# One stream of split 512-column weight pieces for every dense product of a two-layer hybrid trunk

## The chip, the cores and the metric

The kernel runs on one core of a Trainium2 chip. The metric is the device time of one execution in microseconds (us). TensorE is called PE here (its weight loads PEld), VectorE DVE, ScalarE ACT, GpSimd POOL; SyncE (SP) issues most of the transfers.

## The reference, cut to what matters

The model has two layers over 256 latent and 256 context tokens of width 1024; layer 1 updates the latent tokens only, so a row count N is 512 in layer 0 and 256 in layer 1. All data are fp32.

```
mod = silu(c) @ ada_w + ada_b                      # 1024 x 6144, shift, scale, gate
h   = modulate(rms_norm(x, norm1_g), mod[0], mod[1])
qa, ka, va, uh, qw, kw, vw, gts = split(h @ w_in)  # 1024 x 5888
ya = attention(qa, k, v); yw = window_attention(qw, kw, vw); yh = hyena(uh)
m  = sum_b sigmoid(gts[b]) * (y[b] @ w_branch[b])  # three branches, 512 x 1024 each
x  = x + mod[2] * (m @ w_out)                      # 1024 x 1024
t  = modulate(rms_norm(x, norm2_g), mod[3], mod[4])
x  = x + mod[5] * moe(t)                           # 16 experts, w1 w3 1024 x 512, w2 512 x 1024, two per token
```

## The kernel before, in words

Each layer runs through the same stages: the modulation product (ADA) and the Hyena filter; norm and transposes (N1); the input projections QA, KV, QW and U; attention; the Fourier steps (DFT, INV); branch products (BR) and gate products (GATE); the output product (OUT); norm, router; 16 experts; the sum of the two expert rows of each token. Every engine runs its own list, written by hand, and waits on semaphores of the others; `link` marks each step of an engine and waits for it.

Weights come through `ring`, three slots of 2 MB, one load per 512 columns, issued by SP in a fixed order (`weight_loads`); a load waits until the last product that used its slot is done. PSUM has eight banks; `plan_fills` gives each product its bank and its number in it.

A product of fp32 operands (`product`, L1587) goes from `ring` as it is. GATE and the experts split instead: a weight piece is copied by ACT to fp32r (its high part, L986), POOL subtracts that from the original for the low part (L810; in the experts DVE does, L1484), and `three` (L1815) adds high*high, low*high and high*low, each a matmul of its own. The transposed input `HT`, which DVE makes from the N1 transposes (L1119), is split the same way just ahead of the gates (L973 ACT, L804 POOL). QA, KV, QW, U, BR and OUT are plain. The heads' norms go ACT square (L878), DVE sum (L1137), POOL power (L793), DVE scale and rotate (L1165 to L1192). `GATE_GROUPS` has six groups of 512 columns, GATE alternates with BR.

Experts read rows gathered by an index table (`gather_tokens`, L771) and store C rows each, C being 112 or 96 (`store_outputs`, L778). Empty places of the table point at row 0. At the end two rows per token are gathered back (L836).

Of the kernel before, what the change touches and what calls it, by code (L numbers as in the profile page):

```python
# [25 lines left out]
F32 = mybir.dt.float32  # L26
# [83 lines left out]
ALLB = tuple(range(8))  # L110
CAP = (112, 96)
# [3 lines left out]
FAR = 16384.0  # L115
FILTER_BANKS = tuple(range(6))
# [15 lines left out]
def plan_fills():  # L132
# [11 lines left out]
    for l in range(LAYERS):  # L144
# [19 lines left out]
        for t in range(T):  # L164
            add((l, "QA", t), ALLB)
        for t in range(TT):
            add((l, "KV", t), ALLB)
        for t in range(T):
            add((l, "QAT", t), ALLB)
        for t in range(T):  # L170
            add((l, "QW", t), ALLB)
        for t in range(TT):
            add((l, "KVT", t), ALLB)
        for c in range(12):
            add((l, "U", c), ALLB)
        for t in range(T):
            add((l, "QWT", t), ALLB)
# [23 lines left out]
        for t in range(T):  # L201
            for half in range(2):
                add((l, "OUT", half, t), ALLB)
# [44 lines left out]

def build(nc, x, c, ctx_in, c_ctx, ada_w, ada_b, norm1_g, norm2_g, w_in, qk_g, hy_short_w, hy_short_b, hy_f_w1,
# [11 lines left out]
    with ExitStack() as stack:  # L261
# [9 lines left out]
        X = sb("X", [P, TT, D])  # L271
        HT = sb("HT", [P, KD, TT * P])
        ring = sb("ring", [P, SLOTS, SLOT])
        with nc.sbuf_tensor("R1", [P, 12 * 512], F32) as R1:
            pass
        rows_r = stack.enter_context(nc.sbuf_tensor("rows_r", [P, 12 * 512], F32R))
        R2 = sb("R2", [P, TT * D])
# [23 lines left out]
        CR = sb("CR", [16, P])  # L301
# [20 lines left out]
        TOKI = stack.enter_context(nc.sbuf_tensor("TOKI", [P, TT], I32))  # L322
        SIDX = stack.enter_context(nc.sbuf_tensor("SIDX", [P, 2, TT], I32))
        GIDX = stack.enter_context(nc.sbuf_tensor("GIDX", [P, 2, TT], I32))
        IDX = stack.enter_context(nc.sbuf_tensor("IDX", [P, NEXP], I32))
        ZERO = stack.enter_context(nc.sbuf_tensor("ZERO", [P, NEXP], I32))
# [3 lines left out]

        xrows = [nc.dram_tensor(f"xrows{l}", (P * tiles_of(l), D), F32, kind="Internal").ap() for l in range(LAYERS)]
        yrows = [nc.dram_tensor(f"yrows{l}", (NEXP * CAP[l], D), F32, kind="Internal").ap() for l in range(LAYERS)]
        table = [nc.dram_tensor(f"table{l}", (SPILL + 2 * TT * P, 1), I32, kind="Internal").ap()
# [45 lines left out]
        HTP, GW = [], []  # L379
        for l in range(LAYERS):  # L380
            n = KD * P * tiles_of(l)
            HTP.append([parts_r[:, p * n:(p + 1) * n].rearrange("p (k n) -> p k n", k=KD) for p in range(2)])
            room = [parts_r[:, 2 * n + 2 * CHUNK * i:2 * n + 2 * CHUNK * (i + 1)]
                    for i in range((PARTS_COLS - 2 * n) // (2 * CHUNK))] + [YA_r[:, :]]
            GW.append([a.rearrange("p (a n) -> p a n", a=2) for a in room])
# [13 lines left out]
        params_loaded = sem("params_loaded")  # L399
        x_loaded = sem("x_loaded")  # L400
# [43 lines left out]
        gate_used = sem("gate_used")  # L444
        chunk_high = sem("chunk_high")
# [121 lines left out]
        def gate_chunk(l, i, k):  # L567

            n = (len(GATE_GROUPS) * l + i) * KD + k
            b, g = GATE_GROUPS[i]  # L570
            return n, GW[l][(i * KD + k) % len(GW[l])], slot((l, "GATE", b, g))[:, CHUNK * k:CHUNK * k + CHUNK]
# [7 lines left out]
        def residual_no(l, half, t):  # L579
            return (0 if l == 0 else 2 * T0) + 2 * t + half  # L580
# [29 lines left out]
        def _(sp):  # L610
# [18 lines left out]
            def expert_source(l, what, e):  # L629
                w = {"W1": exp_w1, "W3": exp_w3, "W2": exp_w2}[what]  # L630
                return w[l, e].rearrange("(k p) n -> p k n", p=P)
# [10 lines left out]
            for l in range(LAYERS):  # L642
# [29 lines left out]
                def load_expert(what, e):  # L672
                    i = e if isinstance(e, int) else 2
                    kk = FE if what == "W2" else KD
                    sp.dma_start(slot((l, what, i)).rearrange("p (k n) -> p k n", k=kk), expert_source(l, what, e)) \
                        .then_inc(slot_loaded[slot_of((l, what, i))], 16)

                for what, e in (("W1", 0), ("W3", 0), ("W1", 1)):
# [43 lines left out]
        def _(pool):  # L722
# [5 lines left out]
            late = [  # L728
# [1326 lines left out]
```

## Time and profile before

| | us |
|---|---|
| median of 3 runs | 1938.06 (1929.45 to 1949.65) |
| profiled execution, its own time | 1943.15 |
| profiled execution, span | 1941.1 |
| PE busy | 1684.5 (87%) |
| DVE busy | 993.3 (51%) |
| ACT busy | 766.8 (40%) |
| POOL busy | 310.7 (16%) |
| mean DMA rate | 190 GB/s |

Busy shares are means over stages that have different limits. The chain of work that ended last is 54% PE, 20% DMA and 14% DVE.

### The profile page before, as it was taken

To read this page: it belongs to the slowest core of one execution; us is meant where nothing else is said; L and a number is where in the kernel's file an instruction comes from. 1 tells how busy PE (TensorE), PEld (TensorE's weight loads), DVE (VectorE), ACT (ScalarE), POOL (GpSimd) and SP (SyncE) were. 2 spreads that over 40 slices of the span, in tenths; PEclk is the share of its full clock that TensorE was granted. 3 is DMA by queue.
4 is the path that set the end of the run, shared out by engine and by line. 5 is a ranking of instruction groups with operands and counts; after the bars stand their busy time and mean duration, and the time that the engine had idled before them with its cause. 6 is when DMAs were issued, how large, how long until landed. Compare 5 with 4: busy or idle time off the path is not lost.

```text
span 1941.1 us, 21852 instructions
## 1 busy us (share of the span) xinstructions
PE 1684.5 (87%) x7601; PEld 1131.3 (58%) x7601; DVE 993.3 (51%) x1483; ACT 766.8 (40%) x1198; POOL 310.7 (16%) x309
## 2 busy tenths in 40 slices
PE   2989999989999996699999847999789957999994
PEld 0344446667676545466777514486589745666663
DVE  0243326873111215488888555337712155888885
ACT  0201114442222102477877502114333125787773
POOL 4012100003232201111111010200055311111111
PEclk8689999999999997799999968999989978999997
DMA  9932121000133123599999987231013536999994
GB/s 298 362 112 87 46 84 44 1 1 0 44 130 115 37 76 121 177 363 374 372 382 376 379 326 264 79 138 44 1 44 140 208 108 215 372 374 382 379 381 168
DMA packets 157264, 369.05 MB, mean 190 GB/s; under 512 B 5575, under 2 KB 10164, under 8 KB 157188
## 3 DMA queue, kind: packets, MB, share of 16 engines
q1 hardware_dynamic: 145624, 332.09, 47.4%
q0 software_dynamic: 11200, 35.93, 5.6%
q8 instruction: 48, 0.79, 0.2%
q14 instruction: 28, 0.23, 0.0%
q10 hardware_dynamic: 364, 0.03, 0.0%
HBM read 350.17 MB, written 17.85 MB: 190 GB/s over the span
## 4 chain that ended last, share of the span: by engine, by line
PE 54%; DMA 20%; DVE 14%; issue 5%; ACT 3%; SPq 1%; POOL 1%; DVEq 0%; POOLq 0%; ACTq 0%
PE bank L1587 30%; PE bank L1815 17%; DMA ring<-in_exp_w 15%; DVE parts_r L1484 2%; DMA ring<-in_ada_w 2%; DVE HT L1119 2%; PE bank L1699 2%; ACT parts_r L1015 2%; DVE rows_r L1484 2%; PE bank L1749 1%; DVE R L1324 1%; DMA R<-yrows,GIDX 1%; DVE NMX L1313 1%; PE bank L1758 1%; DMA yrows<-R 1%
## 5 line engine op out<-in xcount | busy, mean ns | idle before, releaser
L1815 PE MATMUL bank<-parts_r 128*96 128x512 f32 (+3 forms) x2496 | 570.8, 379 | 42.1 <-DVE parts_r L1484 24.8
L1815 PEld LDWEIGHTS bank<-parts_r 128*96 128x96 f32 (+2 forms) x2496 | 401.8, 178 | 170.3 <-DVE parts_r L1484 37.6
L1484 DVE TENSOR_TENSOR parts_r<-ring,parts_r 128x1024 fp32r<-128x1024 f32 x288 | 338.7, 1219 | 72.3 <-ACT parts_r L1015 72.0
L1015 ACT CAST parts_r<-ring 128x1024 fp32r<-128x1024 f32 x288 | 293.7, 1051 | 89.7 <-DMA ring<-in_exp_w 61.6
L1587 PE MATMUL bank<-ring,HT 128*128 128x512 f32 x320 | 142.2, 606 | 9.4 <-DVE HT L1119 9.4
L1815 PE MATMUL bank<-rows_r,parts_r 128*112 128x512 f32 (+1 forms) x576 | 148.4, 393 | 0.0
L1484 DVE TENSOR_TENSOR rows_r<-ring,rows_r 128x1024 fp32r<-128x1024 f32 x96 | 117.3, 1222 | 23.7 <-ACT rows_r L1015 23.6
L1587 PE MATMUL bank<-R,ring 128*128 128x512 f32 (+1 forms) x384 | 125.9, 486 | 0.0
L1587 PE MATMUL bank<-HT,ring 128*128 128x512 f32 (+1 forms) x384 | 124.2, 486 | 0.0
L771 POOL DMA_INDIRECT R<-xrows,IDX x32 | 59.1, 1845 | 383.9 <-PE bank L1897 377.4
L1815 PEld LDWEIGHTS bank<-rows_r,parts_r 128*112 128x112 f32 (+1 forms) x576 | 96.6, 168 | 36.9 <-DVE rows_r L1484 0.3
L1587 PEld LDWEIGHTS bank<-ring,HT 128*128 128x128 f32 x320 | 62.1, 195 | 86.9 <-issue 77.0
L1377 DVE TENSOR_TENSOR TMP<-TMP,bank 128x512 f32<-128x512 f32 (+1 forms) x32 | 17.8, 555 | 175.5 <-PE bank L1587 175.5
L1699 PE MATMUL bank<-ring,CC 128*32 128x512 f32 x384 | 65.6, 812 | 47.5 <-DMA ring<-in_ada_w 42.7
L810 POOL TENSOR_TENSOR parts_r<-ring,parts_r 128x512 fp32r<-128x512 f32 x64 | 82.5, 1290 | 143.4 <-ACT parts_r L986 140.6
L1587 PEld LDWEIGHTS bank<-R 128*128 128x128 f32 x640 | 78.4, 198 | 41.4 <-issue 23.2
L1587 PEld LDWEIGHTS bank<-HT,ring 128*128 128x128 f32 x384 | 72.8, 190 | 50.3 <-issue 45.4
L1015 ACT CAST rows_r<-ring 128x1024 fp32r<-128x1024 f32 x96 | 100.6, 1048 | 1.3 <-PE bank L1815 1.3
L1587 PEld LDWEIGHTS bank<-R,ring 128*128 128x128 f32 x384 | 72.4, 190 | 48.3 <-issue 43.1
L1587 PE MATMUL bank<-R 128*128 128x128 f32 x640 | 87.4, 290 | 12.3 <-DVE R L1324 12.3
L1587 PE MATMUL bank<-ring,R 128*128 128x512 f32 x192 | 83.2, 594 | 2.8 <-DVE R L1378 2.6
L1815 PE MATMUL bank<-parts_r,YA_r 128*128 128x512 f32 (+1 forms) x384 | 82.0, 363 | 0.0
(210 smaller groups left out, 1809.1 us busy)
## 6 DMA issues: line engine op xcount, KB each, us to landing
ring<-in_exp_w SPq DMA_DIRECT2D x96, 2048.0 KB, 11.9
ring<-in_ada_w SPq DMA_DIRECT2D x24, 2048.0 KB, 14.3
ring<-in_w_in SPq DMA_DIRECT2D x22, 2048.0 KB, 7.9
ring<-in_w_branch SPq DMA_DIRECT2D x6, 2048.0 KB, 8.0
ring<-in_w_out SPq DMA_DIRECT2D x4, 2048.0 KB, 8.2
yrows<-R POOLq DMA_DIRECT2D x16, 448.0 KB, 7.4
yrows<-R POOLq DMA_DIRECT2D x16, 384.0 KB, 7.1
ring<-in_w_in SPq DMA_DIRECT2D x4, 1024.0 KB, 9.9
```

What stands on the lines that cost most here:

```text
L771: pool.indirect_dma_start(out=XROW[0:C, :], out_offset=None, in_=xrows[l][:, :], in_offset=bass.IndirectOffsetOnAxis(ap=IDX[0:C, e:e + 1], ...
L810: link(nc.gpsimd.tensor_tensor(dst[:, 1, :], src, dst[:, 0, :].bitcast(F32), ALU.subtract), gate_low, n + 1)
L1015: nc.scalar.copy(WP[b][:, 0, :], src).then_inc(chunk_high, 1)
L1119: ins = ts(HT[:, k, SEQ * s:SEQ * s + SEQ], bank(key)[:, SEQ * s:SEQ * s + SEQ], AM[:, norm, k, s:s + 1], MOD[:, (24 if norm else 0) + k, ...
L1313: link(nc.vector.tensor_reduce(nm, bank(key)[:, 0:nk], AX_X, ALU.max, negate=True))
L1324: read(nc.vector.tensor_copy(PTB[:, u % 3, 0:nk], bank(key)[:, 0:nk]), key)
L1484: tt(WP[b][:, 1, :], src, WP[b][:, 0, :].bitcast(F32), ALU.subtract).then_inc(chunk_low, 1)
L1587: ins = mm(dst, a, b, start=(i == 0), stop=(i == len(pairs) - 1))
L1699: ins = mm(bank(key)[c0:c0 + 32, :], CC[:, k, :], w[:, k, :], start=(k < 4), stop=(k >= 4), tile_position=(0, c0))
L1749: full(mm(bank(key)[:, 0:nk * P], QT[rows, kind, r, t * P:(t + 1) * P], KT[rows, kind, k0 * P:(k0 + nk) * P], start=True, stop=True), key)
L1758: ins = nc.tensor.transpose(bank(key)[:, j * P:(j + 1) * P], PB[:, u % 3, j * P:(j + 1) * P], ident[:, :])
L1815: ins = mm(dst, a[p], b[q], start=(first and i == 0), stop=(last and i == 2))
```

## The change

In words, part by part:

- QA, KV, QW, U, BR and OUT use split pieces in `three` as GATE did. `Stream` lists the pieces of a layer in the order of use: 48 for the projections, with five buffers (`PROJ_W`), then 88 for BR, GATE and OUT, with six (`GATE_W`). ACT makes all high parts, POOL the low parts, save those of BR, which DVE makes.
- Projections and OUT now run with k outermost, all row tiles (or four column blocks) of a group at once, each in its own bank. QAT moves behind QW. OUT runs half by half.
- `HT` is split once, as N1 is read: ACT writes the high part `HT_r`, DVE the low part into `X_r`, the buffer of the residual X. X is loaded again from the inputs (layer 0) or from a copy `xsaved` that ACT's queue stored (layer 1).
- Branch inputs and the merged rows are split by ACT and DVE (`YP`, `MTH`, `MTL`).
- 26 of POOL's constant loads move from the start to behind the last ADA product of layer 0 (`load_rest`).
- Expert weights are loaded with row index "(p k)" in place of "(k p)": a partition reads 16 KB in one run. XROW and GM are transposed with stride 8 and 4 in place of blocks. 
- Empty table places hold 8192; gathers and the expert stores, now indirect too and sorted by token, skip them by a bounds check.

```diff
+PROJ_BUFS, GATE_BUFS = 5, 6
+PROJ_CHUNKS = 6 * KD
...
-                for k in range(KD):
-                    pool.wait_ge(ht_high, KD * l + k + 1)
-                    link(nc.gpsimd.tensor_tensor(HTP[l][1][:, k, :], HT[:, k, 0:N], HTP[l][0][:, k, :].bitcast(F32),
-                                                 ALU.subtract), ht_low, KD * l + k + 1)
...
+                if l == 0:
+                    wait_full(pool, (0, "ADA", 11))
+                    load_rest()
+                chunks = streams[l].chunks
+                for i in range(len(chunks)):
+                    if chunks[i][0][0] != "BR":
+                        pool.wait_ge(gate_high, high_no(l, i) + 1)
+                        dst = chunk_parts(l, i)
+                        link(nc.gpsimd.tensor_tensor(dst[:, 1, :], chunk_weights(l, i), dst[:, 0, :].bitcast(F32),
+                                                     ALU.subtract), gate_low, high_no(l, i) - vector_no(l, i) + 1)
+                    for what, after in (("QA", KD), ("KV", 2 * KD), ("QW", 3 * KD)):
+                        tiles = TT if what == "KV" else tiles_of(l)
+                        if i == after + AHEAD:
+                            for t in range(2):
+                                rms_heads(l, what, t)
+                        if i == after + AHEAD + 1:
+                            for t in range(2, tiles):
+                                rms_heads(l, what, t)
...
-                pool.dma_start(yrows[l].rearrange("(c e) d -> c e d", e=NEXP)[:, e, :], YROW[0:CAP[l], :]) \
+                C = CAP[l]
+                pool.indirect_dma_start(out=yrows[l][:, :],
+                                        out_offset=bass.IndirectOffsetOnAxis(ap=IDX[0:C, e, 1:2], axis=0),
+                                        in_=YROW[0:C, :], in_offset=None,
+                                        bounds_check=2 * P * tiles_of(l) - 1, oob_is_err=False) \
...
+            def token_rows(l, what, tiles):
+
+                i0 = streams[l].first[what]
+                for k in range(KD):
+                    w = chunk_parts(l, i0 + k)
+                    pe.wait_ge(ht_low, KD * l + k + 1)
+                    wait_low(pe, l, i0 + k)
+                    for t in range(tiles):
...
+                        ins = three(bank(key)[:, :], [HTP[p][:, k, t * P:(t + 1) * P] for p in range(2)],
+                                    [w[:, p, :] for p in range(2)], k == 0, k == KD - 1)
...
-                            ins = nc.tensor.transpose(bank(key)[:, q * C:(q + 1) * C], XROW[0:C, k * P:(k + 1) * P],
+                            ins = nc.tensor.transpose(bank(key)[:, q * C:(q + 1) * C], XROW[0:C, k:D:KD],
```

POOL's list around the projections of layer 0, before. HS holds the head sums, ST the row sums, R is the trace's name for a buffer that several names share.

```order
L752 DMA IF<-in_k_idft 128x4x256
L752 DMA MASK<-in_k_mask 128x2x256
...
L786 TENSOR_TENSOR ST<-ST,HALF 128x1 [waits pool_steps]
L792 TENSOR_SCALAR HS<-HS 128x8 [waits head_sums,rstd_ready]
L793 TENSOR_TENSOR HS<-HS,HALF 128x8 [waits pool_steps]
L792 TENSOR_SCALAR HS<-HS 128x8 [waits head_sums,head_rstd]
```

The same place after the change, from the power steps of the rows on; R2_r and parts_r are the five piece buffers:

```order
L844 DMA FW<-in_hy_f_w2 64x64
L904 TENSOR_TENSOR parts_r<-ring,parts_r 128x512 [waits gate_high]
L904 TENSOR_TENSOR R2_r<-ring,R2_r 128x512 [waits gate_high,gate_low] x4
L904 TENSOR_TENSOR parts_r<-ring,parts_r 128x512 [waits gate_high,gate_low]
L904 TENSOR_TENSOR R2_r<-ring,R2_r 128x512 [waits gate_high,gate_low] x4
...
L890 TENSOR_SCALAR HS<-HS 128x8 [waits head_sums,gate_low]
L891 TENSOR_TENSOR HS<-HS,HALF 128x8 [waits pool_steps]
...
L904 TENSOR_TENSOR R2_r<-ring,R2_r 128x512 [waits gate_high,head_rstd]
```

The 26 loads (L844) and the low parts (L904) now stand in one list with the head powers (L891), so a low part waits behind a head sum of DVE.

ACT's list between QW and U of layer 0, before:

```order
L882 COPY R<-bank 128x4x128 x4
L878 ACTIVATE TMP<-bank 128x512 x4
L882 COPY R<-bank 128x2x128 x4
L938 ACTIVATE R<-bank,PC 128x512 x12
L882 COPY R<-bank 128x4x128 x4
```

and after:

```order
L982 ACTIVATE TMP<-bank 128x512 x4
L986 COPY R<-bank 128x4x128 x4
L986 COPY R<-bank 128x2x128 x4
L1036 CAST R_r<-ring 128x512 x3
L1036 CAST parts_r<-ring 128x512
L1036 CAST R_r<-ring 128x512 x4
L1043 ACTIVATE R<-bank,PC 128x512 x4
L1036 CAST parts_r<-ring 128x512
```

The high parts (L1036) are threaded between the squares (L982), the copies of the transposes (L986) and the convolution starts (L1043), which now come in fours.

## Rows read from the trace of the kernel before

**Rows 1.** Stages: window, its us, busy us of five engines, granted clock, DMA share, GB/s

```profile
125.70:183.20 57.50, 57.50 (x130) 25.40 (x131) 17.80 (x42) 5.78 (x13) 12.85 (x14) 0.96 0.11 37
496.00:675.00 179.00, 179.00 (x640) 121.15 (x638) 24.99 (x34) 35.55 (x58) 49.52 (x39) 0.99 0.21 76
790.00:1108.00 318.00, 295.13 (x1362) 219.77 (x1363) 253.60 (x252) 235.81 (x286) 37.19 (x32) 0.99 0.98 355
```

**Rows 2.** Groups of instructions: line, engine, form, count | busy us, mean ns | idle before

```profile
L810 POOL TENSOR_TENSOR parts_r<-ring,parts_r 128x512 fp32r<-128x512 f32 x64 | 82.5, 1290 | 143.4 <-ACT parts_r L986 140.6
L986 ACT CAST parts_r<-ring 128x512 fp32r<-128x512 f32 x64 | 39.7, 620 | 78.3 <-PE bank L1815 76.9
L793 POOL TENSOR_TENSOR HS<-HS,HALF 128x8 f32<-128x8 f32 x20 | 32.8, 1638 | 1.7
L1165 DVE TENSOR_TENSOR TMP<-bank,HS 128x512 f32<-128x512 f32 x12 | 8.3, 691 | 1.8 <-POOL HS L793 1.4
```

**Rows 3.** Chain that ended last, in order of time: start us, us, what

```profile
213.33 82.42 PE bank L1587 x192
...
455.56 13.90 PE bank L1587 x32
...
532.98 21.77 PE bank L1815 x96
554.75 13.73 PE bank L1587 x32
...
676.56 55.22 PE bank L1587 x128
...
864.54 1.23 DVE rows_r L1484
...
1056.01 1.23 DVE rows_r L1484
...
1271.22 41.46 PE bank L1587 x192
...
1464.75 11.51 PE bank L1815 x96
...
1538.47 8.27 DMA ring<-in_w_out
...
1662.84 1.23 DVE rows_r L1484
...
1868.81 1.23 DVE rows_r L1484
```

**Rows 4.** Timeline, one of POOL's constant loads, and the end of ADA in layer 0

```profile
16.55 0.85 POOL L752 DMA_DIRECT2D IF<-in_k_idft  x1
...
107.85 1.95 PE L1670 MATMUL bank<-PICK,TMP 128*128 128x2 f32 x16
...
116.37 9.23 DVE L1119 TENSOR_SCALAR HT<-bank,AM,MOD 128x256 f32<-128x256 f32 x16 [1.28 <-PE bank L1598]
```

**Rows 5.** Timeline, DVE's last step ahead of the attention of layer 0

```profile
298.28 2.29 DVE L1297 TENSOR_TENSOR R<-R 128x2048 f32<-128x2048 f32 x1
```

**Rows 6.** Timeline, one expert: where PE and ACT stand

```profile
1031.59 1.56 PE L1815 MATMUL bank<-rows_r,parts_r 128*112 128x512 f32 x6
1031.73 2.94 ACT L1015 CAST parts_r<-ring 128x1024 fp32r<-128x1024 f32 x3 [2.58 <-DMA ring<-in_exp_w]
...
1034.09 1.66 PE L1815 MATMUL bank<-parts_r 128*112 128x512 f32 x6 [0.94 <-DVE parts_r L1484]
...
1035.59 0.93 PE L1897 MATMUL bank<-ident,R 112*128 112x112 f32 x8
```

**Rows 7.** DMA in three windows of one expert (columns as in group 1)

```profile
1005.00:1006.00 1.00, 1.00 (x7) 0.72 (x6) 1.00 (x2) 1.00 (x3) 0.00 (x0) 1.00 1.00 291
1010.00:1011.00 1.00, 1.00 (x6) 0.77 (x5) 0.92 (x1) 0.05 (x1) 0.00 (x0) 1.00 1.01 402
1018.00:1019.00 1.00, 1.00 (x6) 0.77 (x5) 1.00 (x2) 0.98 (x2) 1.00 (x1) 1.00 1.05 387
```

More of the change, by code:

```diff
@@ L200, in plan_fills @@
                 add((l, "BR", b, 4 * g + q), (q,))
-        for t in range(T):
-            for half in range(2):
+        for half in range(2):
+            for t in range(T):
                 add((l, "OUT", half, t), ALLB)
@@ L923, in _ @@
+                for i in range(1, KD + AHEAD):
+                    high(i)
                 for t in range(T):
                     head_square(l, "QA", t)
+                for i in range(KD + AHEAD, 2 * KD + AHEAD):
+                    high(i)
                 for t in range(TT):
                     head_square(l, "KV", t)
+                for i in range(2 * KD + AHEAD, 3 * KD + AHEAD):
+                    high(i)
+                for t in range(T):
+                    head_square(l, "QW", t)
@@ L987, in _ @@
+                    end = first[("GATE", b, g)] + KD + AHEAD_GATES
+                    for i in range(begin, end):
+                        high(i)
+                        if i == first[("GATE", b, g)] + 6 and j in (2, 4):
+                            wait_full(act, (l, "BR", GATE_GROUPS[j - 1][0], KD - 1))
+                            round_branch(b)
+                    begin = end
                     for ch in range(4 * g, 4 * g + 4):
@@ L1810, in _ @@
                 gate_rows(l, 0)
-                def three(dst, a, b, first, last):
-                    for i, (p, q) in enumerate(((0, 0), (1, 0), (0, 1))):
-                        ins = mm(dst, a[p], b[q], start=(first and i == 0), stop=(last and i == 2))
-                    return ins
                 def branch(b, g):
-                    wait_slot(pe, (l, "BR", b))
-                    wb = slot((l, "BR", b)).rearrange("p (k n) -> p k n", k=CH)
+                    i0 = streams[l].first[("BR", b, g)]
                     for ch in range(4 * g, 4 * g + 4):
@@ L1837, in _ @@
+                    if j:
+                        branch(b, g)
+                for half in range(2):
+                    i0 = streams[l].first[("OUT", half)]
+                    for k in range(KD):
+                        w = chunk_parts(l, i0 + k)
+                        pe.wait_ge(m_low, KD * l + k + 1)
+                        wait_low(pe, l, i0 + k)
+                        for t in range(T):
+                            key = (l, "OUT", half, t)
                             if k == 0:
```

480 lines of the change are left out of this document (319 added, 161 removed).

## The prediction, made before the changed kernel ran

> **What bounds the kernel now.** I read the windows by stage first [rows 1]. In the windows of QA and KV (125.7 to 183.2) and of gates and branches (496 to 675) PE is busy all the time at a granted clock of 0.96 to 0.99, while DVE, ACT and POOL are busy for 10% to 31% and the DMA for a fifth. The dense stages are PE's. In the experts of layer 0 PE is busy 295 of 318 us, but the DMA share is 0.98 at 355 GB/s: two near limits at once. Then the groups give the price of one instruction [rows 2], and the chain in order of time gives whole products [rows 3]. A chain row "x32" of a plain product holds 16 products, since each fp32 product leaves two records.
>
> **What a product costs.** A BR half of layer 0 is 16 plain products of 512 columns in 13.73 us, 0.858 each. A GATE group is 96 split matmuls in 21.77 us, 0.227 each, so 0.680 for the three that replace one [rows 3]. The saving is 0.178 us per product of 512 columns. In layer 1 a GATE group (256 columns) takes 11.51 us, 0.120 per matmul and 0.360 per product; a plain one is 41.46/96 = 0.432 (the U group), so 0.072 is saved [rows 3].
>
> **Layer 0, projections.** QA, KV and QW are 32 products each, U 96: 192 x 0.178 = 34.1 us less. It holds only while pieces come. A piece feeds PE for 12 x 0.227 = 2.72 us; ACT needs 0.62 and POOL 1.29 [rows 2], in the shadow of PE. But POOL's list is in order: after piece 3 of the next group come two head powers, after piece 4 two more, and the last waits for DVE. A power costs 1.9 us with its scaling, a DVE head norm about 3 (five passes of 0.43 to 0.69, the row of 0.691 is one) [rows 2]. Counted from the end of QA: ACT's four squares are done at 0.9, piece 3 is low at 2.9, two powers end at 6.9, piece 4 at 8.2, DVE has norm 0, sum 2, norm 1 and sum 3 at 12.7, the fourth power at 14.7, piece 5 at 16.0. PE wants it at 5 x 2.72 = 13.6: a stall of 2.4. The same count gives 2.8 at KV to QW (V copies delay the squares) and 3.4 at QW to U, and about 1 for U's banks, which ACT must first copy out. Sum 9.6; net -24.5.
> The start does not move much. Before, PE waits for all of DVE's 9.23 us (L1119) and starts at 125.66. Now it could start after the first k, near 119, but the 26 moved loads start on POOL when the last ADA product is done, at 107.85. They hold POOL for 0.6 to 1 us each (the row of 0.85 is one) [rows 4], overlapping a little, in all some 16 us, so the first low part comes at 125. The lighter DMA at the start (about 1 MB at 360 GB/s) gives 1 to 2.5 us back. Net -1, bounds -3 and +3.
>
> **Behind U.** The convolution of the last channel alone and the 2.29 us gate of V stood between U and attention [rows 5]. Now four channels end together: DVE has 4 x 1.55 us of passes, the 2.29, and ten small copies of the token tables (0.2 each). +4.4, in layer 1 +2.
>
> **Gates and branches, layer 0.** 96 BR products x 0.178 = 17.1 us. The split of HT and the first pieces no longer stand in the way, and the first pieces of the next GATE are made ahead; that returns the 6.4 us by which the stage, from 455.6 [rows 3] to 675.0 [rows 1], exceeds 6 x (21.77 + 13.73). DVE's low parts ahead of INV cost 0.5. After the sigmoids, which wait for the second BR block, ACT comes back 6.5 us after the end of GATE, and piece 0 of the next GATE is low at 8.9, when PE wants it at 10.9: covered by 2 us. Net -23.
>
> **OUT, layer 0.** 64 products x 0.178 = 11.4, and 1.5 us of waiting for the merged rows and the slot go, since k = 0 to 3 are ready early: -13. But the four row tiles now end together, and residual, squares and normalisation of all four follow (1.42 us a tile on DVE): +2.2. The reload of X (2 MB) lands behind the second OUT half, near 14 us, and is wanted at 21.8: nothing.
>
> **Experts.** One expert takes (1056.01 - 864.54)/10 = 19.15 us in layer 0 and (1868.81 - 1662.84)/11 = 18.72 in layer 1 [rows 3]. PE stands still for 1.1 of these: six matmuls take 6 x 0.232 = 1.39, but the six that begin at 1031.59 are followed only at 1034.09, after ACT has waited 2.58 us for the expert weights [rows 6]. The change leaves PE's and ACT's work as it is and lightens the DMA. Gathers and stores move 0.92 MB of 7.2 per expert in layer 0; with 1024 tokens' rows in 1792 places 43% of that is empty, in layer 1 two thirds. The rate falls to 291 GB/s in the window where such rows are in flight, against 387 without, and 402 where most rows in flight are 4 KB long [rows 7]. The 16 KB runs should be at least as fast. So PE becomes the bound, at 18.05 and 17.75 us, with DVE at 17.1 close below. -1.1 x 14 = -15.4 and -0.97 x 14 = -13.6.
> A row first: eight of the expert's transposes take 0.93 us, 0.116 each, four more the same [rows 6]; no row of PE shows a stationary operand read with a stride. The Trainium skill (SBUF - State Buffer, Door 1: The DMA port swizzle) says SBUF reads in lines of 16 bytes and that an access that crosses to a new line pays; the new strides of 32 and 16 bytes cross at each element. By that page the transposes would be slower, which is the second rival below; by the row they cost what they cost now. I take the row's price, since they are 12 of 84 matmuls, and keep a doubling for the range.
>
> **Layer 1.** N1 to the end of QA: PE may start when k = 0 is split, 7 us earlier, but ACT's order gives piece 1 only after all eight high parts of the input, and POOL then makes a piece per 1.3 us; QA ends 6 earlier. KV gains 5.6 (32 x 0.178). QW loses: a piece feeds PE for 1.36 only, and the four KV powers stand in POOL's list: +9.4 of stall against 2.8 gained. U gains 6.9, less 4 for waits on POOL and on banks, and 2 us of transposes and waits ahead of QW go. The stage: -6 - 5.6 + 6.6 - 3 - 2 = -10. GATE and BR: 96 x 0.072 = 6.9, and 10 for the split and first pieces that no longer wait (120.6 us against 6 x 18.4 now), less 2 of new waits (ACT and POOL behind the sigmoids need 6.05 against BR's 5.76 us): -15. OUT: 32 x 0.178 = 5.7 and most of the DMA wait: the second half's load of 8.27 us [rows 3] is now behind the first half's 10.9 us; this nets -6 with +0.8 for the joint end. The store of X for reloading is issued some 15 us ahead of its wait: 0.
> POOL and DVE now work side by side. The row of POOL's 1290 ns [rows 2] was taken where DVE was busy for 14% [rows 1]. The Trainium skill (SBUF - State Buffer) says that a DVE step with two SBUF inputs and a GpSimd step that reads SBUF exclude each other. By it the projections of layer 1 would lose another 5 to 10 us; by the row, none.
>
> **Sum.** Layer 0: -1 - 24.5 + 4.4 - 23 - 13 + 2.2 - 15.4 = -70.3. Layer 1: -10 + 2 - 15 - 6 - 13.6 = -42.6. Together -113, from the profiled execution's 1943: 1830 us. From the median, 1938, it would be 1825; the profile lies 0.3% above, and I stay with 1830.
>
> **Rivals.**
> 1. The experts keep their pace, because the empty rows still move, or another engine (DVE, 17.1 us of work) sets it. For it: DVE and ACT alternate in the same rows. Against: PE's only long gap comes from the DMA. +29: 1859.
> 2. The slower side. Strided weight loads of the transposes, in PE's list in the experts' loop. For it: nothing in the trace shows such a load. With a factor f it costs 12 x 0.116 x (f - 1) x 32 = 44.5 x (f - 1), since PE is the bound: f = 2 gives 1875, and from f = 3.5 the kernel is slower than before; f = 5 gives 2008.
> 3. POOL falls behind in the projections, since its list mixes powers, loads and low parts and DVE may hold it up. For it: its margin in layer 1 is 1.29 of 1.36. Against: 2.72 in layer 0. Stalls of 20 double: with 5 to 10 more, 1857.
> 4. That the products save nothing, as three matmuls with three weight loads take as long as a plain one: 0.178 x 352 + 0.072 x 192 = 76.5 us less gain, 1907. Against: the GATE rows show such matmuls at 0.227 with two kinds of buffers.
>
> **Chances.** Forecast 0.55 (own range 1805 to 1848); rival 1 0.15; rival 2 with f near 2 0.13, with f over 3.5 0.03; rival 3 0.12; rival 4 0.02. A change of less than about 1% can't be told from none here. Faster by over 1%: 0.95, within 1% 0.02, slower 0.03. The range of 1803 to 1880 takes in the cases at 1857, 1859 and 1875; what is left out is f above 2, rivals that come together, and a better result than the bounds.
>
> **What would show it.** QA to U of layer 0 in some 147 us, with PE waits on POOL (low parts) of 2 to 4 us after QA, KV and QW; the first low part near 124; GATE plus BR groups of 32.7 and 17.3 us; OUT in 43.6 and 22; experts at 18.0 and 17.7 us with no PE wait that leads to the DMA; and transposes of an expert still in 0.93 us. I would be wrong if the transposes are longer, if ACT still waits on expert weights, or if the waits on POOL exceed 20 us in sum.

## The result, and the profile after

The changed kernel takes 1883.6 us (median of 4 runs, 1881.8 to 1884.7) against 1941.1 of the kernel before on the same chip: a ratio of 0.971, 95% interval 0.965 to 0.976. It gained 57 us where 113 were forecast, and the time lies 3.6 us above the range. The profiled execution has a span of 1882.9 us, 58.2 under the 1941.1 of before.

First the stages of after, by windows; the columns are those of [rows 1]: from the first product of QA to the first scores in layer 0, gates and branches, 13 experts of layer 0, and the projections of layer 1.

```profile
120.30:279.60 159.30, 144.56 (x616) 117.25 (x616) 55.94 (x95) 51.57 (x87) 81.98 (x69) 0.95 0.20 72
444.40:640.00 195.60, 195.52 (x860) 160.99 (x861) 55.57 (x71) 68.86 (x111) 67.86 (x50) 1.00 0.21 76
786.38:1018.00 231.62, 231.62 (x1081) 179.11 (x1080) 209.20 (x207) 192.68 (x232) 24.44 (x25) 1.00 0.99 380
1162.40:1273.00 110.60, 90.08 (x507) 78.72 (x505) 55.66 (x97) 51.21 (x91) 79.71 (x63) 0.89 0.28 99
```

Gates and branches, and the experts, have no idle PE left. The projections have: 14.7 us in layer 0, 20.5 in layer 1, where the stages of before had next to none.

The instruction groups of after that answer to [rows 2], and one more of DVE:

```profile
L904 POOL TENSOR_TENSOR R_r<-ring,R_r 128x512 fp32r<-128x512 f32 x76 | 104.4, 1373 | 71.1 <-ACT R_r L1036 66.8
L1036 ACT CAST R_r<-ring 128x512 fp32r<-128x512 f32 x76 | 47.2, 620 | 98.7 <-PE bank L1844 97.7
L891 POOL TENSOR_TENSOR HS<-HS,HALF 128x8 f32<-128x8 f32 x20 | 32.8, 1642 | 1.7
L1335 DVE TENSOR_TENSOR TMP<-bank,HS 128x512 f32<-128x512 f32 x12 | 8.3, 692 | 25.2 <-POOL HS L891 25.0
L1362 DVE TENSOR_TENSOR R<-R,TMP 128x512 f32<-128x512 f32 x8 | 11.3, 1418 | 0.3
```

And the chain in order of time, which answers to [rows 3]:

```profile
222.26 51.54 PE bank L1844 x219
...
444.36 33.05 PE bank L1844 x144
477.48 205.12 PE bank L1844 x903
...
797.52 0.87 PE bank L2137 x8
...
1013.76 0.87 PE bank L2137 x8
...
1047.45 8.45 DMA yrows<-R,IDX
...
1085.27 0.29 DVE PC L1374
...
1156.40 1.13 PE bank L1825 x4
...
1492.89 22.24 PE bank L1844 x90
```

From 444.36 to 682.60 PE works through BR, GATE and OUT with one short gap: 238.2 us where before took 276.2. The transposes of one expert follow those of the last at (1013.76 - 797.52)/12 = 18.02 us (19.15 before), in layer 1 at 17.96 (18.72).

With such anchors the two executions divide as follows. S is the first scores product, exp the first exponential of attention, PC DVE's copy of the parameter rows behind the expert sum.

| stretch | before | after | difference | forecast |
|---|---|---|---|---|
| start to N1, layer 0 | 115.1 | 104.4 | -10.7 | together |
| N1 to QA | 10.5 | 15.9 | +5.4 | -1 |
| QA to S | 173.5 | 159.3 | -14.2 | -24.5 |
| S to exp | 3.5 | 7.9 | +4.3 | +4.4 |
| exp to BR | 152.9 | 156.9 | +4.0 | 0 |
| BR to the end of OUT | 276.2 | 238.2 | -38.0 | -36 |
| end of OUT to the first expert | 62.1 | 66.1 | +4.0 | +2.2 |
| experts | 309.8 | 296.7 | -13.1 | -15.4 |
| end of experts to PC | 46.2 | 39.9 | -6.3 | 0 |
| PC to N1, layer 1 | 52.3 | 71.1 | +18.8 | 0 |
| N1 to S | 112.5 | 116.6 | +4.1 | -10 |
| S to exp | 3.3 | 4.5 | +1.2 | +2 |
| exp to BR | 100.0 | 102.1 | +2.1 | 0 |
| BR to the end of OUT | 149.7 | 135.6 | -14.1 | -21 |
| end of OUT to the first expert | 45.6 | 47.2 | +1.6 | (in -21) |
| first expert to the end | 327.9 | 320.6 | -7.3 | -13.6 |

The gain is where the products are, and half of the forecast's is missing. Five places are seen in the trace.

**The projections of layer 0.** PE's waits, grouped (columns: who waited for whom, us in total, times, longest):

```profile
PE bank L1844 <- POOL R_r L904: 11.9, 3, 4.8
PE bank L1844 <- DVE X L1451: 9.5, 2, 9.3
```

Behind each of the three waits for POOL PE ran for a while at the lower of its two clock levels, 1.2 GHz: the granted clock was 0.51, 0.50 and 0.59 in the 3.4 to 4 us behind them. Windows of the stretch behind the second (at 190.00, after 4.79 us of idling) and the one after it:

```profile
190.00:194.00 4.00, 4.00 (x10) 3.17 (x11) 1.32 (x1) 0.00 (x0) 3.77 (x4) 0.50 0.00 0
194.00:199.00 5.00, 5.00 (x20) 4.06 (x19) 0.00 (x0) 0.62 (x1) 2.55 (x2) 0.83 0.00 0
```

**The projections of layer 1.** PE waits for POOL five times between 1162 and 1273, 18.0 us in sum. The longest wait, 5.5 us, is in QA, for the second piece; the next two, 4.9 and 3.8 us, are in QW, where PE is idle for 9.8 us and the granted clock is 0.72. The waits of after, then QW before and after (windows):

```profile
PE bank L1844 <- POOL R_r L904: 14.2, 4, 5.5
PE bank L1844 <- POOL parts_r L904: 3.8, 1, 3.8
```

```profile
1255.57:1270.18 14.61, 14.61 (x42) 6.91 (x40) 3.19 (x9) 2.90 (x6) 3.67 (x4) 1.00 0.42 145
1203.60:1228.38 24.78, 15.03 (x50) 11.02 (x49) 11.16 (x31) 8.30 (x17) 17.18 (x16) 0.72 0.24 85
```

**The start of QA.** PE waits 9.34 us behind the transposes, for DVE. QA's first row tile goes to bank 0, and that bank holds block 6 of N1 until DVE has read it, between 119.06 and 120.18 (timeline of PE, then of DVE):

```profile
104.40 6.58 PE L1825 MATMUL bank<-ident,R 128*128 128x128 f32 x32 [4.54 <-DVE AM L1437]
120.32 0.76 PE L1844 MATMUL bank<-parts_r,HT_r 128*128 128x512 f32 x1 [9.34 <-DVE X L1451]
```

```profile
119.06 1.12 DVE L1451 TENSOR_SCALAR X<-bank,AM,MOD 128x256 f32<-128x256 f32 x2
```

**The layer boundary.** The second ADA product of layer 1 waits 36.96 us:

```profile
1085.70 3.64 PE L1960 MATMUL bank<-ring,CC 128*32 128x512 f32 x16 [36.96 <-DVE PC L1374]
```

`plan_fills` deals banks in turn. The projections left the common turn in the change, and so PR of layer 1, the transposed parameter rows, moved from bank 3 to bank 7, one of the two of ADA and MOD. DVE reads PR only behind the whole expert sum. Before, five ADA products ran between the last expert and PC; now one does, and the ring's loads stand still behind it.

**DVE beside POOL.** L1362, a DVE step with both inputs in SBUF, took 693 ns in the kernel before (its L1192) and takes 1418 on average now; L1335, which reads a bank and one SBUF buffer, keeps its 692. The row of before, and one pair of after in the timeline, POOL and then DVE:

```profile
L1192 DVE TENSOR_TENSOR R<-R,TMP 128x512 f32<-128x512 f32 x8 | 5.5, 693 | 0.3
```

```profile
151.48 1.48 POOL L904 TENSOR_TENSOR R_r<-ring,R_r 128x512 fp32r<-128x512 f32 x1
```

```profile
151.85 1.66 DVE L1362 TENSOR_TENSOR R<-R,TMP 128x512 f32<-128x512 f32 x1
```

POOL ends at 152.96 and DVE 0.55 later, though it began at 151.85: it all but stood still as long as POOL worked. The Trainium skill (SBUF - State Buffer, SBUF: two separate sides) says that a GpSimd step that reads SBUF and a DVE step with two SBUF inputs exclude each other for the whole instruction, and for this pair the trace agrees. Beside POOL's powers it doesn't. They read SBUF too, but only 128x8, and the DVE step with two SBUF inputs that ran wholly inside one (L1345, eight times in this trace) kept its 0.69 us each time:

```profile
149.75 1.65 POOL L891 TENSOR_TENSOR HS<-HS,HALF 128x8 f32<-128x8 f32 x1
```

```profile
150.20 0.69 DVE L1345 TENSOR_TENSOR R<-TMP,CG 128x512 f32<-128x512 f32 x1
```

### The profile page after: what moved, and what is told of

Read it like the earlier page. It is cut to its first block, busy times and chain, and to the rows that moved or that the text cites. A ratio compares the mean times of both kernels' runs of the same rounds, so it can differ in the third digit from the quotient of the medians.

```text
span 1882.9 us, 24081 instructions
## 1 busy us (share of the span) xinstructions
PE 1613.1 (86%) x8241; PEld 1235.9 (66%) x8241; DVE 1114.9 (59%) x1598; ACT 911.2 (48%) x1430; POOL 469.5 (25%) x421
## 4 chain that ended last, share of the span: by engine, by line
PE 70%; DVE 14%; DMA 5%; POOL 3%; issue 3%; ACT 3%; SPq 1%; DVEq 0%; POOLq 0%; ACTq 0%
PE bank L1844 55%; PE bank L1814 6%; DMA ring<-in_ada_w 2%; PE bank L1960 2%; PE bank L2137 2%; DVE R L1514 1%; PE bank L1996 1%; DVE NMX L1503 1%; PE bank L2005 1%; POOL HS L891 1%; POOL table L857 1%; POOL R_r L904 1%; PE bank L1909 1%; PE bank L1931 1%; PE bank L2147 1%
## 5 line engine op out<-in xcount | busy, mean ns | idle before, releaser
L1844 PE MATMUL bank<-parts_r 128*112 128x512 f32 (+3 forms) x2244 | 547.3, 388 | 7.5 <-issue 3.5
L1844 PEld LDWEIGHTS bank<-parts_r 128*112 128x112 f32 (+2 forms) x2244 | 375.5, 176 | 124.4 <-issue 5.5
L1711 DVE TENSOR_TENSOR parts_r<-ring,parts_r 128x1024 fp32r<-128x1024 f32 x288 | 342.0, 1220 | 19.9 <-ACT parts_r L1185 15.9
L904 POOL TENSOR_TENSOR parts_r<-ring,parts_r 128x512 fp32r<-128x512 f32 x130 | 178.1, 1370 | 492.6 <-ACT parts_r L1036 485.0
L1844 PE MATMUL bank<-HT_r,parts_r 128*128 128x512 f32 (+1 forms) x752 | 185.8, 338 | 2.5 <-POOL parts_r L904 1.6
L1036 ACT CAST parts_r<-ring 128x512 fp32r<-128x512 f32 x166 | 103.1, 621 | 132.9 <-PE bank L1844 126.4
L1844 PEld LDWEIGHTS bank<-HT_r,parts_r 128*128 128x128 f32 x752 | 128.6, 189 | 19.9 <-POOL parts_r L904 4.2
L1844 PE MATMUL bank<-X_r,parts_r 128*128 128x512 f32 (+1 forms) x376 | 126.3, 336 | 0.0
L904 POOL TENSOR_TENSOR R_r<-ring,R_r 128x512 fp32r<-128x512 f32 x76 | 104.4, 1373 | 71.1 <-ACT R_r L1036 66.8
L1844 PE MATMUL bank<-R_r,HT_r 128*128 128x512 f32 x252 | 86.8, 420 | 19.9 <-POOL R_r L904 19.9
L1814 PE MATMUL bank<-R 128*128 128x128 f32 x640 | 87.0, 289 | 12.4 <-DVE R L1514 12.3
L1036 ACT CAST R_r<-ring 128x512 fp32r<-128x512 f32 x76 | 47.2, 620 | 98.7 <-PE bank L1844 97.7
L1008 ACT COPY TMP<-bank 128x512 f32<-128x512 f32 x24 | 14.1, 586 | 148.7 <-PE bank L1960 148.0
L1844 PE MATMUL bank<-HT_r,R_r 128*128 128x512 f32 (+1 forms) x304 | 77.5, 346 | 6.9 <-POOL R_r L904 6.2
## 6 DMA issues: line engine op xcount, KB each, us to landing
ring<-in_w_in SPq DMA_DIRECT2D x4, 1024.0 KB, 12.3
```

The source lines that it names most:

```text
L904: link(nc.gpsimd.tensor_tensor(dst[:, 1, :], chunk_weights(l, i), dst[:, 0, :].bitcast(F32), ALU.subtract), gate_low, high_no(l, i) - vect ...
L1036: link(nc.scalar.copy(chunk_parts(l, i)[:, 0, :], chunk_weights(l, i)), gate_high, high_no(l, i) + 1)
L1711: tt(WP[b][:, 1, :], src, WP[b][:, 0, :].bitcast(F32), ALU.subtract).then_inc(chunk_low, 1)
L1814: ins = mm(dst, a, b, start=(i == 0), stop=(i == len(pairs) - 1))
L1844: ins = mm(dst, a[p], b[q], start=(first and i == 0), stop=(last and i == 2))
```

## The experiments

Where nothing else is said, each is the changed kernel with one edit, and its time stands against 1883.6. The medians are of 4 to 7 runs.

### The bank of PR, both ways

```diff
-        add((l, "PR"), ALLB)
+        if l:
+            turn[ALLB] += 1
+            add((l, "PR"), (3,))
+        else:
+            add((l, "PR"), ALLB)
```

> The changed kernel with one number different: the bank of layer 1's transpose of the parameter rows (PR). In the changed kernel the rotation puts it in bank 7, which every second ADA product of layer 1 uses, and DVE reads it only after the sum of the experts' rows: PE waits 37.0 us in front of the second ADA product. Here it is in bank 3, as in the kernel before. Theory (the bank holds up the modulation of layer 1): three ADA products run while the expert rows come back, as before, from DVE's copy of PR to layer 1's N1 it takes about 52 us again in place of 71, and the time is 1883.6 - 18 = 1866 us (1862 to 1870). Rival (the ADA weights come late in any case, since the loads are at the DMA's limit at the end of the experts): the wait moves to the ring's loads, 1880 us (1877 to 1884).

Measured 1875.5 us: -8, between the two. PC to N1 fell from 71.1 to 58.2 us, but from the end of the experts to PC it now takes 46.4 again and not 39.9: the ADA weights and the gathers of the expert rows share the DMA, and the standing ring had let the gathers through (a reading of this order; no run has the gathers alone). PE's wait moved to the loads, 16.7 us (before: 15.0). So the wait of 37 us costs 13 at its place and gives 6.5 back ahead of it. From the last expert to N1 this run takes 104.6 us, where after takes 111.0 and before 98.5: by these single executions the bank is about half of the loss there, and no run isolates the rest. The opposite edit, the kernel before with PR of layer 1 in bank 7:

> The kernel before with one number different: PR of layer 1 in bank 7, where the rotation of the changed kernel puts it. Theory (this bank alone makes the loss at the layer boundary): PE waits about 37 us in front of the second ADA product, PC to N1 takes 70 us in place of 52, the expert rows come back some 6 us sooner, and the time is 8 to 13 us over the kernel before. Rival (the loss needs the changed kernel's other timing): within 3 us of before.

Measured 1953.0, against 1940.4 of before: ratio 1.007 (1.005 to 1.010). Its timeline has the same wait:

```profile
1144.86 3.63 PE L1703 MATMUL bank<-ring,CC 128*32 128x512 f32 x16 [37.42 <-DVE PC L1208]
```

PC comes 5.4 us earlier, PC to N1 takes 65.9 us and not 52.3. That is inside the theory's 8 to 13: the loss by the bank, 8 to 13 us in the three comparisons of this document, needs nothing else of the change.

### The start of QA: bank, loads, ACT's order

```diff
-            add((l, "N1", k), ALLB)
+            add((l, "N1", k), (k,))
```

> The changed kernel with layer 0's eight N1 transposes in banks 0 to 7 in order, not in 2 to 7, 0, 1. Theory (QA's first row tile uses bank 0, which holds N1's block 6 until DVE has read it, at 120.18 us; PE starts at 120.32): the start is then set by the first low piece of POOL, ready at 116.6, so QA starts 3.7 us earlier, and the time is 1880 us (1878 to 1882). Rival (PE waits for low parts of the input, not for the bank): start at 120.3, 1883.6.

Measured 1879.4, and N1 to QA in 12.3 us in place of 15.9: the theory.

```diff
-                    wait_full(pool, (0, "ADA", 11))
-                    load_rest()
...
+                    if i > 3 * KD + AHEAD + 1:
+                        for dst, src in rest[0:2]:
+                            pool.dma_start(dst, src).then_inc(rest_loaded, 16)
+                        rest = rest[2:]
```

> The changed kernel with POOL's 26 constant loads issued two at a time behind the low pieces of U, not in one block ahead of the first piece. POOL is then free at 99 us. Theory (bank 0 sets the start of QA, see the kernel with other banks): the first low piece is made near 103, but QA still starts near 120; 1883 us (1881 to 1885) and PE's wait ahead of QA stays over 8 us. Rival (the block of loads sets the start, as the prediction had it): QA starts near 112, and the time is 1876 us.

Measured 1882.8, N1 to QA in 15.1. POOL began the first low piece at 96.8, and still the row of PE reads as follows: the bank held it, as the theory had it.

```profile
116.42 0.77 PE L1845 MATMUL bank<-parts_r,HT_r 128*128 128x512 f32 x1 [9.19 <-DVE X L1452]
```

Both edits together with ACT's order:

```diff
+                    if k > 3:
+                        wait_full(act, (l, "N1", KD - 1))
+                        high(k - 3)
-                for i in range(1, KD + AHEAD):
+                for i in range(PROJ_BUFS, KD + AHEAD):
```

> The changed kernel with three edits around the start of QA: N1's blocks of layer 0 in banks 0 to 7 in order, POOL's 26 constant loads behind U's pieces, and in both layers ACT's high parts of pieces 1 to 4 between the last four blocks of the input instead of behind all eight. Theory (bank, POOL's loads and ACT's order hold the start one after the other, so each edit alone gives little: the first two alone gave 4 and 1 us): in layer 0 the first product starts near 109, the fourth tile's bank is free at 114, QA ends near 134 in place of 142.4; in layer 1 the wait of 5.5 us for the second piece shrinks by 3. Time 1883.6 - 8.5 - 3 = 1872 us (1869 to 1876). Rival (DVE's low parts of the input, 1.9 us a block, set the pace in any case): -4 for the bank alone, 1879 us.

Measured 1872.2. N1 to the first product takes 6.1 us in layer 0 (row below), N1 to S in layer 1 112.9 and not 116.6.

```profile
112.71 0.47 PE L1848 MATMUL bank<-parts_r,HT_r 128*128 128x512 f32 x1
```

Three holders stood one behind the other: bank, POOL's loads, ACT's order. The first two, taken away alone, gave 4 and 1 us; all three gave 11.4, layer 1's share of 3.7 included. ACT's order alone was not run.

What the 26 loads cost at their old place, the start:

> The changed kernel with POOL's 26 constant loads back at the start, as in the kernel before. Theory (they were in the way of the ADA weights at the start, whether by bytes or by number): N1 of layer 0 begins near 112 in place of 104.4 us; QA still waits for DVE's reading of bank 0, so it comes 16 us later and the time is 1891 us (1887 to 1894). Rival (the earlier N1 has another cause, such as the split of the input or other loads): N1 at 104 to 106, 1884 us.

Measured 1893.4, which is 9.8 us over the changed kernel, and N1 at 110.3:

```profile
110.31 6.34 PE L1825 MATMUL bank<-ident,R 128*128 128x128 f32 x32 [5.62 <-DVE AM L1437]
```

In the window from 10 to 20 us the DMA moves 264 GB/s with these loads (first row) and 394 without (second row, the changed kernel), at a share of 1.05 in both:

```profile
10.00:20.00 10.00, 0.67 (x2) 0.36 (x2) 0.87 (x3) 0.31 (x1) 9.84 (x18) 1.00 1.05 264
```

```profile
10.00:20.00 10.00, 4.31 (x18) 1.04 (x18) 0.87 (x3) 0.71 (x2) 0.00 (x0) 1.00 1.05 394
```

At the same busy share a third less is moved. By bytes alone the loads' 1.15 MB would be 2.9 us at 394 GB/s (an estimate); so they cost by the time that their rows hold the queues. Of the 9.8 us, 5.9 are seen at N1 and 5.1 at QA (125.4 for 120.3); the rest lies behind QA and is not assigned. Nor are the loads the whole of the earlier N1: the kernel before, with these loads at the same place, reached N1 at 115.1, 4.8 us later still. Between 70 and 90 us its granted clock was 0.62 and 0.52, in this run 0.93 and 1.00, and no run isolates why.

### POOL's list in the projections

`AHEAD` is 3 here: pieces 3 and 4 of the next group are the places of the powers.

```diff
-                        if i == after + AHEAD:
-                            for t in range(2):
-                                rms_heads(l, what, t)
-                        if i == after + AHEAD + 1:
-                            for t in range(2, tiles):
-                                rms_heads(l, what, t)
+                        if 0 <= i - after - AHEAD < tiles:
+                            rms_heads(l, what, i - after - AHEAD)
```

> The changed kernel with the head powers of POOL spread: one row tile's power behind each piece (pieces 3, 4, 5, 6 of the next group), not two behind piece 3 and two behind piece 4. Work and counts are the same. Theory (the order of POOL's list, in which a power waits for DVE's norm of an earlier tile, makes the stalls of 11.9 us in layer 0 and 18.0 in layer 1, and each is followed by a stretch at a lower granted clock, 0.82 and 0.72 in layer 0): the waits on POOL fall to about 5 and 11 us, the time to 1871 us (1867 to 1875). Rival (POOL has too little time in sum, 1.35 us a piece with DVE beside it where layer 1's PE needs 1.36, and the order doesn't matter): waits as before within 3 us, 1881 us.

Measured 1860.1: -23.5, twice the theory's -12.6. The same work in another order. The waits on POOL in layer 0 are gone, all of them (the theory left 5 us), in layer 1 they are 16.4 us in sum (the theory: 11). These are the two windows, from QA to S:

```profile
119.06:260.26 141.20, 138.37 (x616) 113.52 (x617) 54.84 (x95) 51.57 (x87) 84.28 (x69) 0.98 0.23 81
1145.16:1250.41 105.25, 86.32 (x507) 74.76 (x505) 54.80 (x97) 51.41 (x92) 79.61 (x63) 0.97 0.29 104
```

Against the windows of after, layer 0 is 18.1 us shorter: PE idles 11.9 less, and its busy time for the same 616 records fell by 6.2, from 144.6 to 138.4. That is the clock: 0.95 became 0.98. Here a wait costs half as much again as it lasts. In layer 1 PE idles only 1.6 less and its busy time fell by 3.8: the waits of 3.8, 4.9 and 2.7 us became four of 1.7 and one of 2.2, and the clock went from 0.89 to 0.97.

Can DVE take pieces from POOL in layer 1? This one starts from the kernel with all edits, below; `piece_low` makes one low piece on DVE:

```diff
-                    if chunks[i][0][0] != "BR":
+                    if not streams[l].on_vector[i]:
...
                     head_norm(l, what, t)
+                    if l and what == "KV":
+                        piece_low(2 * KD + 4 + t)
```

> The kernel with all edits, and in layer 1 DVE makes ten of POOL's 48 low pieces of the projections: the last four of QW and two of each U group. Theory (in layer 1 POOL is the bound of this stage by its sum: from QW on 32 pieces of 1.33 us and six powers of 1.85 are 53.7 us where PE needs 32 x 1.36 = 43.5; with the order of the powers mended there were still 9 us of waits on POOL there): the waits fall to about 3 us, the time by 6 us (3 to 9) against the kernel with all edits. Rival (DVE, which has the norms and the convolution there, and the powers' chain are the bound): no change within 2 us, the waits move to DVE.

Measured 1842.7, 12 us slower than the kernel with all edits: worse than theory and rival, though the waits moved to DVE as the rival had it. N1 to S of layer 1 has 9.8 us of the loss. The pieces stand behind norms that wait for powers: DVE waits for POOL's powers for 13.2 us between 1150 and 1210. PE's waits on the pieces, in sum 19.5 us on both in place of 13.5 on POOL:

```profile
PE bank L1861 <- DVE R_r L1469: 10.5, 3, 6.9
PE bank L1861 <- POOL R_r L907: 4.7, 7, 2.1
PE bank L1861 <- DVE parts_r L1469: 4.0, 1, 4.0
```

DVE is busy for 78 of the 132 us from 1113 to 1245, so the work that moved was not too much for it; its place in DVE's list is the likelier cause. Whether a better place exists was not tried.

### Behind U

```diff
-                link(tt(UC[:, 8:12, 0:N], UC[:, 8:12, 0:N], UC[:, 4:8, 0:N], ALU.mult), gated_v, l + 1)
...
-                for s in attention_steps(l):
+                for n, s in enumerate(attention_steps(l)):
+                    if n == 12:
+                        link(tt(UC[:, 8:12, 0:N], UC[:, 8:12, 0:N], UC[:, 4:8, 0:N], ALU.mult), gated_v, l + 1)
```

> The changed kernel with what DVE does between the last convolution and the first scores moved: the small copies of the token tables stand ahead of the last four channels, where DVE is idle for 15 us, and the 2.3 us gate of V behind the twelfth step of attention. Theory (this is pure waiting of PE and ACT for DVE): 4.3 us less in layer 0 and 1.3 in layer 1, 1878 us. Rival (DVE is the engine that sets the pace in attention, so the gate of V costs the same there): only the 2.0 us of copies are gained, 1881.5 us.

Measured 1876.0, 2 us under the theory. S to exp is 3.5 and 3.3 us again, as before the change.

### Experts: runs or empty rows

```diff
-                                 expert_source(l, what, e, "(p k) n -> p k n")) \
+                                 expert_source(l, what, e)) \
...
-                            ins = nc.tensor.transpose(bank(key)[:, q * C:(q + 1) * C], XROW[0:C, k:D:KD],
+                            ins = nc.tensor.transpose(bank(key)[:, q * C:(q + 1) * C], XROW[0:C, k * P:(k + 1) * P],
...
```

> The changed kernel with the expert weights loaded as before, row index (k p), so 2 or 4 KB a run, and the experts' transposes in blocks without stride. Empty rows are still skipped. Theory (the empty rows carried the experts' gain, PE is the bound at 18.02 us): period 18.0 to 18.1, transposes 0.87 us for eight in both, 1884 us (1881 to 1888). Rival (the long runs carried it): period 18.8 and 18.5, 1883.6 + 14 x 0.8 + 14 x 0.5 = 1902 us. If the strided transposes cost PE anything, the eight take less than 0.87 us here and the period is under 18.0.

The four transposes of GM change in the same way. Measured 1893.9, between the two. In the chain, the end of ACT's wait for weights comes every (1003.85 + 12.12 - 779.08 - 13.20)/12 = 18.64 us, in layer 1 every 18.58 (by the transposes, 18.4):

```profile
762.57 0.77 PE bank L2137 x8
...
779.08 13.20 DMA ring<-in_exp_w
...
1003.85 12.12 DMA ring<-in_exp_w
```

Eight transposes take 0.77 us in blocks and 0.87 with the stride in the chain; in the timeline, where the prediction read 0.93, it is 0.93 and 1.04.

```diff
-            nc.gpsimd.memset(NONE[:, :, :], NOWHERE).then_inc(ones_ready, 1)
+                nc.gpsimd.memset(NONE[:, :, 0:1], 0).then_inc(ones_ready, 1)
+                nc.gpsimd.memset(NONE[:, :, 1:2], 2 * P * tiles_of(l)).then_inc(ones_ready, 1)
...
```

> The changed kernel in which empty table places are moved again: they gather row 0 and store to one spare row of the result table, so each gather and store moves all C rows. The 16 KB runs stay. Theory (the empty rows carried the gain): the DMA has 0.4 MB more per expert at a share of 0.99 already, period 19.0 in layer 0 and 18.6 in layer 1, 1883.6 + 14 x (1.0 + 0.6) = 1906 us (1898 to 1912). Rival (the long runs made the room): period up by 0.2 at most, 1888 us.

Measured 1888.4: the rival's number. Periods of 18.2 in layer 0 and 17.96 in layer 1. Both undone:

> The changed kernel with both halves of the experts' change undone: weights with row index (k p) and block transposes, and empty places moved. Theory (runs and empty rows both load the one DMA, and PE's 17.9 to 18.0 us a period hide most of what either saves alone): the periods of the kernel before, 19.05 and 18.7, and 1883.6 + 14 x 1.03 + 14 x 0.76 = 1909 us (1903 to 1913), 10 us more than the sum of 10.3 and 4.8 over the changed kernel. Rival (the two add up): 1899 us.

Measured 1904.8, between the two: 21 over the changed kernel, where the two alone make 15.1. Periods of 19.04 and 18.50. The long runs are the larger half (10 us), the empty rows the smaller (5). That some 6 us more go if both are undone, since PE's 18 us would hide part of each, is not shown: the four runs lie between 1895.4 and 1907.7, and by the periods of layer 0 (1.02 us for 0.62 and 0.18) it would be 3.

### All edits together

> The changed kernel with all edits of the runs so far that gained: PR of layer 1 in bank 3, N1's blocks in banks 0 to 7, the constant loads behind U's pieces, the powers spread, pieces 1 to 4 between the last blocks of the input, DVE's work behind U moved. Alone they gave 8.1, 11.4 (three of them together), 23.5 and 7.6 us. Theory (they are waits at different places, one after the other on the path): the sum of 50.6 less a little overlap in layer 1, 1835 us (1829 to 1841), the time that the prediction gave. Rival (with the order right POOL's sum of work is the bound in both layers, and gains at the start come back as waits on POOL): 1846 us (1842 to 1852).

> The kernel with all those edits but PR of layer 1 still in bank 7. Theory (the bank costs 8 us net: PE's wait of 37 us makes the ADA stage 13 to 19 us longer, and while PE waits, the ring's loads stand still, so the expert rows come back 6 to 7 us sooner): 8 us over the kernel with all edits (6 to 10). Rival (the loads of the ADA weights bound that stage, the bank hardly matters once the rest has moved): within 2 us.

| kernel | us | ratio to before, 95% |
|---|---|---|
| changed kernel | 1883.6 | 0.971 (0.965 to 0.976) |
| with all edits | 1830.9 | 0.942 (0.938 to 0.946) |
| with all but the bank of PR | 1841.8 | 0.949 (0.945 to 0.953) |

The gains add up: 52.7 us against a sum of 50.6. The bank is worth 10.8 in this company. The two windows from QA to S (the first begins 1.0 us behind QA's first product):

```profile
113.91:256.30 142.39, 136.88 (x613) 110.94 (x611) 66.56 (x118) 57.49 (x98) 102.66 (x97) 1.00 0.28 88
1123.14:1225.39 102.25, 86.23 (x508) 73.94 (x506) 54.26 (x96) 51.00 (x91) 79.15 (x63) 0.98 0.31 107
```

In layer 0 PE idles for 5.5 us, in layer 1 still for 16. That the total meets the forecast of 1830 is chance as far as the sum goes: this kernel also has gains that the forecast did not count.

## Why the prediction was half right

- **The price of a product** (0.178 and 0.072 us less) held. BR to the end of OUT in layer 0 took 38.0 us less, 36 forecast. With the waits on POOL gone, QA to S takes 141.2 us: 32.3 under before, of the 34.1 that the products were to save.
- **The projections of layer 0 (-24.5, measured -14.2).** The stalls were placed rightly, after QA, KV and QW, and came out at 11.9 us for the 8.6 counted at these three places. The step that failed is that a stall was charged at its own length, and that the waits were 3.3 us longer. PE's clock falls behind a stall, and 6.2 us of slower products follow. The count also took DVE's norm at the durations of before, while beside POOL one of its five steps takes twice as long (1418 ns for 693).
- **The start (-1, measured -5.3).** The first low part was ready at 116.6, not 125, since the loads began 9 us earlier than counted. The lighter DMA gave about 6 us at N1, not 1 to 2.5: it was priced by bytes. Some 5 us more to N1 have another cause, which stays open. And the bank of QA's first tile, which I did not look up, took 3.7 back.
- **The layer boundary (no term, measured +12.5).** I took the change of banks to matter only inside the projections. The common turn carries on through the layer, and moved one transpose into the banks of ADA. It is the largest miss for which the sum had no row at all; undone it gives 8 to 11, and what is left of the 12.5 is not explained.
- **Layer 1's projections (-10, measured +4.1).** This is the largest miss, 14.1 us. The waits from QW on were placed and sized well: 13.2 us for the 9.4 and 4 counted. Three other terms failed. QA was to end 6 us earlier and ends 0.5 earlier (N1 to its end 25.5 for 26.0): PE starts 4.5 us earlier, then waits 5.5 for the second piece and runs at 0.50 behind it. QW loses 10.2 us, not 6.6: its waits are the 9.8 us forecast, and the rest is the clock of 0.72, which had no term. From U to S, where 5 us were to be gained, nothing is (44.6 us for 44.4). The term missing in layer 0 is missing here too: 3.8 of the 5.4 us that the new order of powers gives there are clock.
- **Layer 1's gates and OUT (-21, measured -14.1).** A pair of groups takes 36.7 us, (1489.6 - 1379.6)/3, and not 34.6. PE waits for only 2.8 us in the three pairs (2 counted); it is busy for 107.2 where 864 matmuls of 0.120 make 103.7, and what the rest is was not isolated. OUT, behind a wait of 2.6 us for the merged rows, is 22.2, as forecast.
- **Experts (-15.4 and -13.6, measured -13.1 and -7.3).** The periods are as forecast in layer 0 (18.02 for 18.05) and 0.2 long in layer 1 (17.96 for 17.75). PE is the bound now, busy for all 231.62 us of the window; the rest of the miss lies in the tails. The credit was given to both halves together, and the runs shift it to the 16 KB runs.
- **Rival 2** is settled: a factor of 0.87/0.77 = 1.13 for the strided transposes, 0.16 us an expert with the four others, 5 us in all. So the sign "still in 0.93" failed, by a tenth. The Trainium skill (SBUF - State Buffer, Door 1: The DMA port swizzle) says that each access that crosses to a new line of 16 bytes pays, and these strides cross at each element: the trace agrees in direction, and the row shows how little of it PE feels.
- **Rival 3** came true in part: the waits on POOL were 11.9 and 18.0 us, over the 20 in sum that I had named as the point where I would be wrong. That the order of POOL's list made them in layer 0, and not its sum of work, is shown by the kernel with the powers spread.
- **Rival 4** did not come, but its sum was short: it left out layer 1's other 96 products of 512 columns. With them it is 0.178 x 448 + 0.072 x 192 = 93.6 us and 1924, not 1907.
- **Not explained:** attention to BR is 4.0 and 2.1 us longer with the same work. The granted clock over these windows is 0.95 and 0.93 against 0.97 and 0.95, and no run here isolates why.

## What to carry to other kernels

When buffers are dealt out by a turn, list what every later user of the turn gets before and after an edit: a bank that moves into another stage's pair can cost more than the edit's own stalls. Price a stall of PE of several us in a run of dense products at its length plus the slow products behind it, and spread the steps that hold an in-order engine rather than grouping them. If several things hold one start, undo them together before you call any of them harmless.

## What the runs showed of the hardware

- After waits of 3.7 and 4.8 us PE's granted clock was 0.51 and 0.50 (1.2 of 2.4 GHz) for the next 3.4 and 4 us, and matmuls followed each other at half pace. In the windows of the 1.7 us waits of layer 1, in the kernel with the powers spread, it stayed at 1.00.
- Waits of 5.5, 3.8 and 4.9 us in layer 1 were each followed by a stretch at 0.50.
- Small constant loads at the start cut the DMA's rate from 394 to 264 GB/s at the same busy share.
- Eight of eight DVE steps with two SBUF inputs that ran inside one of POOL's 1.65 us powers (128x8) kept their 0.69 us, while the one in the pair above, beside POOL's 128x512 subtraction, waited for its end.
- Issuing a gather of the expert rows took POOL 1845 ns before and 985 ns in the changed kernel. Skipping the empty places is not the whole cause: it is 1231 ns with them moved again, 1459 with the short weight runs back, and 1490 with both, where the expert stores are still the new ones. What makes up the rest to 1845 was not isolated. The rows of before, after, and these three in turn:

```profile
L771 POOL DMA_INDIRECT R<-xrows,IDX x32 | 59.1, 1845 | 383.9 <-PE bank L1897 377.4 <-DMA IDX<-table 6.5
```

```profile
L864 POOL DMA_INDIRECT R<-xrows,IDX x32 | 31.5, 985 | 351.8 <-PE bank L2137 343.1 <-DMA IDX<-table 8.7
```

```profile
L867 POOL DMA_INDIRECT R<-xrows,IDX x32 | 39.4, 1231 | 355.4 <-PE bank L2140 346.9 <-DMA IDX<-table 8.5
```

```profile
L864 POOL DMA_INDIRECT R<-xrows,IDX x32 | 46.7, 1459 | 363.5 <-PE bank L2137 354.7 <-DMA IDX<-table 8.9
```

```profile
L867 POOL DMA_INDIRECT R<-xrows,IDX x32 | 47.7, 1490 | 371.9 <-PE bank L2140 363.0 <-DMA IDX<-table 8.9
```
